# Feed-forward edges: last row's column groups reordered with the sums between them, and other places for the temporaries of the second half's first pair of blocks

### Which function is being tuned?

```python
x = x + mixed @ w_o[l]                       # (B, 2048, 2048) @ (2048, 2048)
# ---- SwiGLU channel mixer ----
hf = rmsnorm(x, g_ffn[l])
x = x + (jax.nn.silu(hf @ w_gate[l]) * (hf @ w_up[l])) @ w_down[l]   # hidden 5632
```

### What does the change do?

In the output projection's last row the column groups come in the order 0, 2, 3, 1. VectorE makes block 0's P sums after the add of group 0, T6 after that of group 2, T1 and T3 after that of group 3, and the add of group 1 last. TensorE's one wait ahead of the feed-forward for all bank reads becomes one for each set of four banks, before blocks 0 and 1. For the first two blocks of the second half (44 and 45) the temporaries lie at offset 192, where six of the hidden tiles lie until the down projection has read them; the wait for the output stores moves from block 44 to block 46.

```diff
--- before.py
+++ after.py
@@ -693,8 +693,13 @@
         assert len(places) == NHC and u_base + 8192 + 20 * 1024 <= t7
         tm = conv_end - 8192
         rtf_ = [arena_t[:, tm + 1024 * i:tm + 1024 * (i + 1)].bitcast(F32) for i in range(8)]
-        s4, gt, ht, c11 = rtf_[0:4]
-        sg = [arena_t[:, tm + 4096 + 512 * i:tm + 4096 + 512 * (i + 1)] for i in range(4)]
+
+        def between(kb):
+
+
+            o = 192 if kb in (NBL, NBL + 1) else tm
+            return ([arena_t[:, o + 1024 * i:o + 1024 * (i + 1)].bitcast(F32) for i in range(4)],
+                    [arena_t[:, o + 4096 + 512 * i:o + 4096 + 512 * (i + 1)] for i in range(4)])
 
         plan = Order()
         order = plan.whole()
@@ -726,9 +731,9 @@
         WO_T = ([(24 + c, 28 + c) for c in range(4)])
         wo_seq = []
         for t in range(NT):
-            for cg in range(4):
+            for n, cg in enumerate((0, 1, 2, 3) if t < NT - 1 else (0, 2, 3, 1)):
                 wo_seq.append(("a", t, cg))
-                if cg == 1 and t:
+                if n == 1 and t:
                     wo_seq += [("f", t - 1, 0), ("f", t - 1, 1)]
         place_of = {x: q for q, x in enumerate(wo_seq)}
 
@@ -948,10 +953,11 @@
                     pe.wait_ge(*of("xb2", t))
                     turn(xb2[t % 2], q % 8, 8, 1024 * cg).then_inc(*up("fT", (t, cg)))
 
-            pe.wait_ge(*of("wob", len(wo_seq) - 1))
             for p in range(2):
                 for k in range(NBL):
                     kb, L = NBL * p + k, load_no(p, k)
+                    if kb < 2:
+                        pe.wait_ge(*of("wob", max(q for q in range(len(wo_seq)) if q % 8 // 4 == kb)))
                     if kb == 1:
                         pe.wait_ge(*of("xb2", NT - 1))
                         for g in range(2):
@@ -1148,7 +1154,7 @@
 
 
             for t in range(NT):
-                act.wait_ge(*of("wob", qof(t, 3)))
+                act.wait_ge(*of("wob", qof(t, 3 if t < NT - 1 else 1)))
                 act.wait_ge(*of("fT", (t - 2, 1)) if t > 1 else of("yT", (7, 3)))
                 if t == 0:
                     act.wait_ge(*of("pv", NST - 1))
@@ -1161,8 +1167,9 @@
             act.wait_ge(*of("rst0", NT - 2))
             for kb in range(2 * NBL):
                 b0 = 4 * (kb % 2)
+                (s4, gt, ht, c11), sg = between(kb)
                 act.wait_ge(*of("prod", (kb, "M4")))
-                if kb == NBL:
+                if kb == NBL + 2:
                     for i in range(8):
                         act.wait_ge(*of("ow%d" % i, (0, 3, i)))
                 if kb:
@@ -1430,6 +1437,18 @@
                 dve.tensor_tensor(out=hT[:, 8 * g:8 * g + 8, tsl(t)] if t < 8 else turned2[g], in0=bankb(bk).rearrange("p (k t) -> p k t", k=8),
                                   in1=c_gffn[:, 8 * g:8 * g + 8].unsqueeze(2).to_broadcast([128, 8, 128]), op=ALU.mult).then_inc(*up(name, key))
 
+
+            def weight_sum(kb, name):
+                p, k = kb // NBL, kb % NBL
+                L = load_no(p, k)
+                A11, A12, A21, A22 = blocks(ring[L % 3])
+                if name == "P5":
+                    dve.wait_ge(*of("r%d" % (L % 3), L))
+                    if k > 1:
+                        dve.wait_ge(*of("prod", (kb - 2, "M3")))
+                a, b, j = {"P1": (A11, A22, 0), "P2": (A21, A22, 1), "P5": (A11, A12, 2), "P6": (A21, A11, 3), "P7": (A12, A22, 4)}[name]
+                part(SUM[kb % 2][j], a, b, ALU.add if j < 3 else ALU.subtract, "wsum", (kb, name))
+
             for q, (what, t, cg) in enumerate(wo_seq):
                 if what == "a":
                     row = rows[t % 2][:, cg * 512:(cg + 1) * 512]
@@ -1443,37 +1462,25 @@
                     if (t, cg) == (9, 2):
                         dve.wait_ge(*of("tsum", (0, "T7")))
                         part(T4, B21, B11, ALU.subtract, "tsum", (0, "T4"))
+                    if (t, cg) == (NT - 1, 0):
+                        for name in ("P5", "P2", "P1", "P6", "P7"):
+                            weight_sum(0, name)
+                    if (t, cg) == (NT - 1, 2):
+                        part(T6, B11, B12, ALU.add, "tsum", (0, "T6"))
+                    if (t, cg) == (NT - 1, 3):
+                        part(T1, B11, B22, ALU.add, "tsum", (0, "T1"))
+                        dve.wait_ge(*of("tsum", (0, "T6")))
+                        part(T3, B12, B22, ALU.subtract, "tsum", (0, "T3"))
                 else:
                     scaled(t, cg, q % 8, "wob", q)
 
-
-            def weight_sum(kb, name):
-                p, k = kb // NBL, kb % NBL
-                L = load_no(p, k)
-                A11, A12, A21, A22 = blocks(ring[L % 3])
-                if name == "P5":
-                    dve.wait_ge(*of("r%d" % (L % 3), L))
-                    if k > 1:
-                        dve.wait_ge(*of("prod", (kb - 2, "M3")))
-                a, b, j = {"P1": (A11, A22, 0), "P2": (A21, A22, 1), "P5": (A11, A12, 2), "P6": (A21, A11, 3), "P7": (A12, A22, 4)}[name]
-                part(SUM[kb % 2][j], a, b, ALU.add if j < 3 else ALU.subtract, "wsum", (kb, name))
-
-            dve.wait_ge(*of("wop", (NT - 1, 3)))
-            weight_sum(0, "P5")
-            weight_sum(0, "P2")
-            weight_sum(0, "P1")
-            part(T1, B11, B22, ALU.add, "tsum", (0, "T1"))
-            weight_sum(0, "P6")
-            weight_sum(0, "P7")
-            part(T6, B11, B12, ALU.add, "tsum", (0, "T6"))
-            dve.wait_ge(*of("tsum", (0, "T6")))
-            part(T3, B12, B22, ALU.subtract, "tsum", (0, "T3"))
             for p in range(2):
                 for k in range(NBL):
                     kb = NBL * p + k
                     gate = k % 2 == 0
                     b0 = 4 * (kb % 2)
                     a_, b_, c_, d_ = (bank(b0 + i) for i in range(4))
+                    (s4, gt, ht, c11), sg = between(kb)
                     o = [places[2 * (k // 2) + i][:, 512 * j:512 * j + 512] for i in range(2) for j in range(2)]
                     dve.wait_ge(*of("prod", (kb, "M5")))
                     dve.wait_ge(*of("s4", kb))
@@ -1623,7 +1630,7 @@
             for t in range(NT):
                 pool.wait_ge(*of("root", ("fr", t)))
                 pool.tensor_scalar(out=xb2[t % 2], in0=rows[t % 2], scalar1=stx[t % 2][:, 1:2], scalar2=1.0, op0=ALU.mult, op1=ALU.mult).then_inc(*up("xb2", t))
-            pool.wait_ge(*of("wop", (NT - 1, 3)))
+            pool.wait_ge(*of("wop", (NT - 1, 1)))
             for L in range(1, 134):
                 emptied(L - 1)
                 fill(L + 2)
@@ -1706,7 +1713,7 @@
                 if t > 8:
                     turned_out(t - 1, 0)
                     turned_out(t - 1, 1)
-                sp.wait_ge(*of("wob", qof(t, 3)))
+                sp.wait_ge(*of("wob", qof(t, 3 if t < NT - 1 else 1)))
                 sp.dma_start(out=run_d[tsl(t), :], in_=rows[t % 2]).then_inc(*up("rst%d" % (t % 2), t, 16))
             turned_out(NT - 1, 0)
             turned_out(NT - 1, 1)
```

### What did one profiled run look like?

The page is one execution under the profiler, slowest core; times in us unless marked ns, Lnnn a source line. Parts: engine busy times, 40 slices in busy tenths (PEclk is TensorE's granted clock), DMA queues, the critical chain, the costliest instruction groups (busy, mean ns, idle before and its releaser), DMA issues.

```text
span 2988.4 us, 46497 instructions; the slowest of 8 cores (2978.9 to 2988.4 us)
## 1 busy us (share of the span) xinstructions
PE 2838.4 (95%) x16564; PEld 1396.1 (47%) x16564; DVE 1433.7 (48%) x2604; ACT 700.0 (23%) x1207; POOL 267.7 (9%) x482
## 2 busy tenths in 40 slices
PE   4999998899999799989999999999899999999999
PEld 2656555545544344434444444444344444444444
DVE  4754555455445434376666662200266666650000
ACT  3455565544434411111111110000011111110000
POOL 2421011101100011100000000000000000000000
PEclk9999999899999799999999999999999999999999
DMA  6433200311241644434444446666444444445665
GB/s 184 123 75 65 47 14 12 65 36 23 49 82 24 166 166 154 167 82 85 85 86 87 89 89 160 132 134 134 92 85 85 87 88 89 89 86 109 129 131 125
DMA packets 84846, 284.78 MB, mean 95 GB/s; under 512 B 23696, under 2 KB 38032, under 8 KB 57744
## 3 DMA queue, kind: packets, MB, share of 16 engines
q0 software_dynamic: 24192, 171.98, 32.5%
q1 hardware_dynamic: 60432, 109.83, 11.1%
HBM read 408.66 MB, written 45.09 MB: 152 GB/s over the span
## 4 chain that ended last, share of the span: by engine, by line
PE 87%; DVE 5%; ACT 3%; issue 3%; DMA 2%; POOL 0%; DVEq 0%; ACTq 0%; SPq 0%; POOLq 0%
PE ps L1000 36%; PE ps L1021 20%; PE ps L945 7%; PE ps L788 6%; PE ps L880 5%; PE ps L864 4%; PE ps L835 3%; PE ps L799 2%; PE ps L758 2%; DVE arena L1281 1%; ACT arena L1040 1%; DMA arena<-pos 1%; ACT arena L1080 1%; DMA arena<-wmix 1%; DMA out<-arena 1%
## 5 line engine op out<-in xcount | busy, mean ns | idle before, releaser
L1000 PE MATMUL ps<-arena 128*128 128x512 bf16 x4928 | 1076.6, 380 | 25.3 <-ACT arena L1170 13.3
L1000 PEld LDWEIGHTS ps<-arena 128*128 128x128 bf16 x4928 | 480.2, 98 | 621.0 <-issue 53.7
L1021 PE MATMUL ps<-arena 128*128 128x512 bf16 x2816 | 609.1, 379 | 0.0
L1422 DVE TENSOR_TENSOR arena<-arena,ps 128x512 f32<-128x512 f32 x528 | 362.3, 686 | 360.7 <-PE ps L1000 317.0
L1021 PEld LDWEIGHTS ps<-arena 128*128 128x128 bf16 x2816 | 275.8, 98 | 333.0 <-issue 2.9
L1422 DVE TENSOR_TENSOR arena<-arena 128x1024 bf16<-128x1024 bf16 (+2 forms) x538 | 361.3, 719 | 67.9 <-DMA arena<-wgu 62.7
L1080 ACT ACTIVATE arena<-ps 128x1024 bf16<-128x1024 f32 (+1 forms) x288 | 281.3, 977 | 334.4 <-PE ps L835 331.9
L1422 DVE TENSOR_TENSOR arena<-ps,arena 128x512 bf16<-128x512 f32 (+1 forms) x152 | 104.4, 687 | 486.8 <-PE ps L1021 484.9
L788 PE MATMUL ps<-arena 128*128 128x512 bf16 x1280 | 311.3, 383 | 0.0
L1170 ACT ACTIVATE arena<-ps 128x512 f32<-128x512 f32 x88 | 52.3, 594 | 817.1 <-PE ps L1000 486.9
L945 PE MATMUL ps<-arena 128*128 128x512 bf16 x1024 | 226.4, 382 | 1.7 <-DVE arena L1410 1.7
(11 more groups left out here) (115 smaller groups left out, 1523.1 us busy)
## 6 DMA issues: line engine op xcount, KB each, us to landing
arena<-wgu POOLq DMA_DIRECT2D x88, 1024.0 KB, 7.8
arena<-wd POOLq DMA_DIRECT2D x40, 1024.0 KB, 10.4
arena<-x SPq DMA_DIRECT2D x32, 1024.0 KB, 5.9
arena<-wmix POOLq DMA_DIRECT2D x32, 1024.0 KB, 14.3
run<-arena SPq DMA_DIRECT2D x16, 1024.0 KB, 3.9
arena<-run SPq DMA_DIRECT2D x64, 256.0 KB, 12.4
out<-arena SPq DMA_DIRECT2D x64, 256.0 KB, 15.9
mix<-arena SPq DMA_DIRECT2D x40, 128.0 KB, 1.8
```

The source lines that it names most:

```text
L1000: ins = pe.matmul(bank(b0 + bk), lhsT=lhs[:, kc, :], rhs=rhs[:, kc, :], start=(first and kc == 0), stop=(last and kc == 7), skip_group_che ...
L1021: ins = pe.matmul(bank(i), lhsT=places[ch][:, tsl(i)], rhs=w[:, c, :], start=(ch == 0), stop=(ch == NHC - 1))
L1422: dve.tensor_tensor(out=dst, in0=a, in1=b, op=op).then_inc(*up(name, key))
```

### How long did it take before?

| what | before |
|---|---|
| time, median of 3 | 2991.92 us (2988.84 to 3361.14) |
| profiled execution: its time | 2989.97 us |
| profiled execution: span of the slowest core | 2988.4 us |
| spans of the 8 cores | 2978.9 to 2988.4 us |
| PE busy | 2838.4 us (95%) |
| DVE busy | 1433.7 us (48%) |
| ACT busy | 700.0 us (23%) |
| block products, L1000: PE busy, idle before | 1076.6 us, 25.3 us |
| down projection, L1021: PE busy, idle before | 609.1 us, 0.0 us |

### What was predicted before the run?

The prediction took TensorE (95% busy) to bound the kernel; removing its idle time at two seams, -14.7 us at the second half's start and -2 us at the first seam, together -16.7 from 2990, gave 2973 us, range 2966 to 2981.

### What happened to the run time?

The kernel now needs 0.78% less time.

| | before | after |
|---|---|---|
| time, median of 5 | 2999.84 us (2988.84 to 3509.53) | 2972.63 us (2972.26 to 3383.74) |
| profiled execution: span of the slowest core | 2988.4 us | 2971.1 us |
| spans of the 8 cores | 2978.9 to 2988.4 us | 2963.1 to 2971.1 us |

The ratio is 0.9922, 95% interval 0.9893 to 0.9951. Some executions of either kernel were disturbed (up to 3509.53 us) and are left out of the ratio. The median of before is now of five runs, two of them (3509.53 and 2999.84) new, so it lies above the 2990 that the prediction started from. So the change makes the kernel 0.5 to 1.1% faster. The ratio rests on few executions of before, 2999.84 among them. Of the fifteen taken later for the experiments the fastest seven lie between 2989.27 and 2991.17 us; against their median, 2990.66, the change's 2972.63 is 0.994.

A forecast was written before the change was run, and what follows sets the result against it.

The forecast's parts named there:

- The wait for the output stores at the second half's start goes: Second half's start: with temporaries elsewhere, ScalarE's copy follows the first product at about 2129.8, removing 13.27 us of TensorE idle.
- The term of -14.7 us: Second half's start: sum of 13.27 us idle and 2.4 us half clock removed, 1 us allowed back for weights.
- The half clock behind the long wait goes too: Second half's start: granted clock 0.5 for about 5 us of products after the idle time, costing another 2.4 us.
- At the feed-forward's start three waits become one: Feed-forward's start: waits of 1.16, 1.81 and 4.71 us, idle 7.7, become about 5.7 us; sum -2 us.
- The low clock there stays: Feed-forward's start: the low clock, with 16 matmuls taking 6.46 us instead of 3.5, likely stays.
- All three old waits are behind VectorE's eight sums: Feed-forward's start: TensorE's idle 1.16, 1.81 and 4.71 us all stand behind VectorE's eight sums of 11.58 us.
- Two sums (T1 and T3) ahead of the last add hold back the copy: Feed-forward's start: T1 and T3, 2.3 us each, slip the copy to about 1282.5; TensorE waits some 4.5 us.
- The strongest way to no gain: Second pair's load lands near 2144, holding M7 10 us, and first seam 4 us worse: about 2991 us; no chance given.

### Why was the prediction right, and where its terms were off?

The forecast was 2973 us, and 2972.63 us was measured. It named two seams where TensorE stood idle, the feed-forward's start and the start of its second half; each step, with what the runs showed:

- *The wait for the output stores at the second half's start goes.* This is the main cause of the gain. Before, TensorE stood idle for 13.3 to 15.5 us there, depending on the core, because ScalarE could not copy the first product into a temporary that shared its bytes with the tiles being stored. After, the stretch from the first of those stores to the copy of the second block's first product took 19.4 us in place of 35.6 (medians of eight cores). With that one wait put back into the changed kernel the stretch took 36.7 us and the kernel 2988.96 us. With only this part of the change the kernel took 2976.91 us, a ratio of 0.9959 (0.9943 to 0.9974) to the kernel before.
- *Its size.* The term of -14.7 us was mis-sized; it measured -16.2. It took the idle time from the one profiled core, 13.27 us, the shortest of the eight (median 14.75). It took 2.4 us for the half clock behind it from the same core, which paid the most: the rest of the stretch's gain leaves some 1.6 us for it by the medians (an estimate: 35.6 less 14.75, less the 19.2 that the stretch took where nothing waited). And it allowed 1 us for the second block's weights: they cost most cores little (on four of the eight the stretch was at its shortest, 19.2 us) and 1.68 us on the slowest. The forecast called blocks 44 and 45 two pairs; they are the two blocks, gate and up, of one pair, and its 25 us until the stores are needed are those of two blocks.
- *The half clock behind the long wait goes too.* It did: in the changed kernel the granted clock stayed at 1.00 through the second seam of the profiled core, and with the wait put back it read 0.50 at the end of the wait and for some 4 us behind it. This is the lower of TensorE's two levels, 1.2 against 2.4 GHz. The Trainium skill ("TensorE: Matmul & The Clock Gate", Part 1, What's actually happening) says that a gate lets pass half or all of the clock's pulses by how busy the engine was recently; the trace agrees, with 0.50 after the wait and 1.00 before it.
- *At the feed-forward's start three waits become one.* Right in kind: 1.16, 1.81 and 4.71 us became one of 4.78 us behind ScalarE's copy, at the place that was named; the last add came at 1279.31 us (1279 forecast) and the copy at 1282.81 (1282.5). The term was mis-sized, -2 us against -3.6 measured (the stretch from the squares of row 14 to block 1's copy took 35.6 us in place of 39.2, medians of eight cores). The forecast left 4.5 us of idle time there and another 1 us before M7, the last but one of the block's seven products. The second did not come: VectorE's five sums for the next block were done at 1287.89 us, and the step behind them that M7 waits for takes 0.7, so that it could be done by 1288.6; even at full clock the 24 products ahead of M7 would have kept TensorE busy until about 1288.9 (an estimate: 1283.55 plus 24 times 0.221, as 32 products took 7.07 us); at the half clock that it had, it was busy longer still. So the idle time fell by 2.9 us and not by 2.
- *The low clock there stays.* It did, at about its old price: on the profiled cores it cost 2.9 us before (16 products took 6.46 us against 16 times 0.221) and 1.6 after (40 took 10.48), but over the eight cores 1.4 to 2.9 before and 1.6 to 2.8 after (estimates: the time from M7's start before, or from M2's start after, to the next block's copy, against its length at full clock). The last few tenths of the 3.6 us are not accounted for.
- *All three old waits are behind VectorE's eight sums.* This reading was wrong for two of them, though the sum did not suffer by it. The first, of 1.16 us, was for the row's last add, and the third, of 4.71, ended only when VectorE had made the next block's five sums too, as the timeline before shows (the last line ends at 1290.55, and M7 starts at 1290.69):

```profile
1286.26 0.68 DVE L1422 TENSOR_TENSOR arena<-arena,ps 128x512 f32<-128x512 f32 x1
1286.86 3.09 DVE L1422 TENSOR_TENSOR arena<-arena 128x1024 bf16<-128x1024 bf16 x5
1289.87 0.68 DVE L1422 TENSOR_TENSOR arena<-arena,ps 128x512 f32<-128x512 f32 x1
```

- *Two sums (T1 and T3) ahead of the last add hold back the copy.* Shown: with the two sums behind that add the copy began 3.8 us after M4's start in place of 7.7, the seam took 30.9 us in place of the 35.6 of the whole change, the clock did not fall, and the kernel took 2969.84 us.
- *The strongest way to no gain,* the second block's load landing only with the stores, was not met: the load landed at 2130.8 us and held TensorE for 1.68 us, not 10. It was slow, 12.74 us from issue to landing against a median of 7.8, but it was so before the change too (12.2 us). The Trainium skill ("DMA: Bandwidth & Descriptors", Issuing engines are not separate DMA queues) says that transfers started by different engines run on the same 16 DMA engines and interleave; the trace agrees, as the stores issued by SyncE and the load issued by GpSimd were in flight together and the load was slow, with a mean busy share of the 16 engines of 0.87 from 2119 to 2131 us.

The two terms were both too small, by 1.6 and 1.5 us, and the time still came out within 1 us. That is partly luck: a kernel's time is that of its slowest core, and the unchanged stretch ahead of both seams varies by 8 us among the cores of one execution. The median span of the eight cores fell by 19.3 us, near the 19.8 of the two seams; that of the slowest core fell by 17.3. For the same reason the new order of the last row alone showed no gain beyond its interval in the whole time (0.9978, 0.9942 to 1.0014), while its own stretch was 3.3 us shorter.

### What carries over to other kernels?

Where a stage begins by writing bytes that the stage before it is still storing, the wait lasts until the stores have landed: here stores of 256 KB took 15.5 us (median) from issue to landing, and TensorE idled for 13.3 to 15.5. Move the first blocks' temporaries into bytes whose last reader is already done, and wait for the stores when their bytes are first needed. When work is moved ahead on an engine to fill its idle time, look at what stands behind it in that engine's order: here an add of 0.7 us, which starts a chain on other engines, did better ahead of 4.5 us of sums that are needed later (30.9 us in place of 35.6 for the stretch). Measure a gain of some microseconds in its own stretch on all cores; the whole time hides it in the scatter of stretches that the change does not touch.

### What did the runs show of the hardware?

- The length of an idle stretch did not settle what TensorE's clock did behind it. With only the temporaries and their wait moved, 2.15 us of idle time on the slowest core were followed by a granted clock of 0.50 (0.84 in the first 2 us of products, 0.50 in the next 2). With T1 and T3 moved behind the last add, 2.21 us of idle time on core 6, at the same place, left it at 1.00, as 1.68 us did in the whole change. The two cores from 2120 to 2145 us (shortest, median and longest product in ns, and what TensorE waited for): the longest product took 634 ns on the first and 379 on the second.

```profile
L1005 PE MATMUL ps<-arena x56: 376/379/634, 2129.1 to 2145.0; 128*128 128x512 bf16 x56
...
  DVE arena L1428: 2.1, 1
```

```profile
L1006 PE MATMUL ps<-arena x103: 377/379/379, 2119.8 to 2144.9; 128*128 128x512 bf16 x103
...
  DVE arena L1429: 2.2, 1
```

- Nor did the idle time set what the low clock cost. In the kernel before, the same 4.71 us before the first block's M7 cost 1.4 us on one core and 2.9 on another (estimates: from M7's start to the next block's copy 7.8 and 9.3 us passed, and 6.4 with T1 and T3 moved behind the last add, where the clock stayed at 1.00). In the whole change 4.78 us cost 1.6 us on the slowest core, and with the wait for the stores put back 15.17 us cost its slowest core no more than 2.2 (88 products took 21.61 us against 88 times 0.221 at full clock). The windows of the whole change at the first seam:

```profile
1279.00:1283.50 4.50, 0.00 (x0) 0.00 (x0) 0.98 (x2) 3.09 (x5) 0.52 (x1) 1.00 0.56 233
1283.50:1285.50 2.00, 1.95 (x6) 0.78 (x7) 1.99 (x3) 0.00 (x0) 1.45 (x1) 0.66 0.01 4
1285.50:1287.50 2.00, 2.00 (x6) 0.76 (x5) 2.00 (x4) 0.84 (x1) 0.00 (x0) 0.50 0.00 0
1287.50:1289.50 2.00, 2.00 (x10) 0.88 (x9) 0.87 (x2) 1.04 (x2) 0.00 (x0) 0.99 0.00 0
```

- VectorE and GpSimd slow each other down, now one, now the other: here the one that had begun first kept its speed. In the whole change five sums of 128x1024 took 4.54 us when they began beside GpSimd's scaling of a row (128x2048), which took its usual 1.97 us; the same five took 3.10 us alone. With T1 and T3 moved behind the last add the next scaling began beside T3 and took 3.24 us, and the five sums for block 1, which began before its end, took 4.27 us. The Trainium skill ("GPSIMD Engine Reference", 1. Specifications) says that GpSimd shares its SBUF interfaces with VectorE, with contention when a VectorE instruction has two SBUF inputs; these sums have two, and the trace agrees.
